# A streaming encoder layer on eight cores: two layer-norm products, the residual adds and one feed-forward unit's halves take other places in the order

## The diff under test

The product for the layer norm's mean moves on TensorE from the end of step k = 1 of the woven loop to step k = 2 behind `weigh(0)`, and that for the variance from the end of step 2 to step 3 behind `run(11)`. ScalarE's `conv_root` (logarithm, exponential, table load) moves behind the copy of turn 6, and VectorE's four `conv_scaled` move later. VectorE adds residual tile j ahead of the low half of tile j - 1, where it made the low half of tile j right after its add. The sixth feed-forward unit (W_GU + 5) gets its high half ahead of the norm's root on ScalarE, and its low half ahead of the wait for that root on VectorE; both were made inside the gate loop.

```diff
--- before.py
+++ after.py
@@ -846,18 +846,17 @@
             for k in range(4):
                 if k == 2:
                     weigh(0)
+                    pe.wait_ge(run_evac, AHEAD)
+                    pe.wait_ge(ln_sum, 1)
+                    column_mean(bank(7)[:, 0:W], ones_c, ssum[:, 0:W]).then_inc(ln_mean, 1)
                 run(AHEAD + 2 * k)
+                if k == 3:
+                    pe.wait_ge(ln_added, 3)
+                    column_mean(bank(7)[:, 0:W], ones_c, ln_squares(0)).then_inc(ln_var, 1)
                 turn(2 * k)
                 run_high(AHEAD + 2 * k + 1)
                 turn(2 * k + 1)
                 run_low(AHEAD + 2 * k + 1)
-                if k == 1:
-                    pe.wait_ge(run_evac, AHEAD)
-                    pe.wait_ge(ln_sum, 1)
-                    column_mean(bank(7)[:, 0:W], ones_c, ssum[:, 0:W]).then_inc(ln_mean, 1)
-                elif k == 2:
-                    pe.wait_ge(ln_added, 3)
-                    column_mean(bank(7)[:, 0:W], ones_c, ln_squares(0)).then_inc(ln_var, 1)
                 score((2 * k + 2, 2 * k + 3))
             weigh(1)
             run_high(13)
@@ -1175,10 +1174,10 @@
             for k in range(4):
                 if k == 2:
                     take_high(0)
-                elif k == 3:
-                    conv_root()
                 pack_high(AHEAD + 2 * k)
                 copy_turned(2 * k)
+                if k == 3:
+                    conv_root()
                 if k == 2:
                     for i in range(FT):
                         ln_square(i)
@@ -1244,7 +1243,7 @@
                 act.activation(tmp[:, j % 2, 0:W], xo(j), ACT.Square).then_inc(sq1, 1)
                 if j == 1:
                     highs(W_GU + 3, W_GU + 4)
-            highs(W_GU + 4, W_GU + 5)
+            highs(W_GU + 4, W_GU + 6)
             act.wait_ge(ffn_sum, 1)
             act.activation(rstd[:, 0:W], bank(BANKS[7])[:, 0:W], ACT.Ln, bias=RMS_EPS).then_inc(ffn_log, 1)
             act.wait_ge(ffn_log, 1)
@@ -1258,7 +1257,8 @@
                     highs(W_GU + 2 * f + 4, W_GU + 2 * f + 5)
                 act.wait_ge(prod_done, f + 1)
                 act.activation(p_hi[:, f, :], tmp[:, f % 3, 0:W], ACT.Copy).then_inc(phi, 1)
-                highs(W_GU + 2 * f + 5, W_GU + 2 * f + 6)
+                if f:
+                    highs(W_GU + 2 * f + 5, W_GU + 2 * f + 6)
 
 
             act.preload_act_table_set(LOG_EXP)
@@ -1573,13 +1573,10 @@
                         vs = v[0:DEC, VT - 1, :]
                         dve.scalar_tensor_tensor(out=vs, in0=vs_low, scalar=rcol[0:DEC, VT - 1:VT], in1=vs,
                                                  op0=ALU.mult, op1=ALU.add).then_inc(vs_ready, 1)
+                    pack_low(AHEAD + 2 * k)
                     if k == 3:
                         conv_scaled(0)
                         conv_scaled(1)
-                    pack_low(AHEAD + 2 * k)
-                    if k == 3:
-                        conv_scaled(2)
-                        conv_scaled(3)
                     some_taps(PAIR_TAPS)
                     if k == 1:
                         ln_total()
@@ -1590,6 +1587,8 @@
             normalize(8)
             normalize(9)
             take_low(1)
+            conv_scaled(2)
+            conv_scaled(3)
             conv_swish(0)
             conv_swish(1)
             evacuate(13)
@@ -1656,13 +1655,16 @@
                 else:
                     dve.wait_ge(att_even, j // 2 + 1)
                 dve.tensor_tensor(xo(j), bank(BANKS[j])[:, 0:W], xo(j), ALU.add).then_inc(x1_done, 1)
-                f_low(j)
+                if j:
+                    f_low(j - 1)
                 if j in (4, 6):
                     lows(W_GU + (j - 4) // 2, W_GU + (j - 4) // 2 + 1)
+            f_low(KD - 1)
             for j in range(KD):
                 add_square(j, j % 2, sq1, sq1_added)
                 if j in (1, 4):
                     lows(W_GU + 2 + j // 4, W_GU + 3 + j // 4)
+            lows(W_GU + 4, W_GU + 6)
             dve.wait_ge(ffn_root, 1)
 
             def prod_low(f):
@@ -1677,7 +1679,8 @@
                 dve.tensor_tensor(t, g_bank, rstd[:, 0:W], ALU.mult).then_inc(gate_scaled, 1)
                 if f:
                     prod_low(f - 1)
-                    lows(W_GU + 2 * f + 2, W_GU + 2 * f + 4)
+                    if f > 1:
+                        lows(W_GU + 2 * f + 2, W_GU + 2 * f + 4)
                 dve.wait_ge(silu_done, f + 1)
                 link(dve.tensor_tensor(t, t, rstd[:, 0:W], ALU.mult))
                 dve.wait_ge(unit_done, W_GU + 2 * f + 2)
```

## The program it belongs to

```python
z = rmsnorm(x, g_mix) @ w_in                    # q, k, v (8 heads x 64) and u (2 x 512)
o_attn = softmax(q k^T / 8 + bias, own chunk and 8 before) @ v
y = depthwise_conv31(a * sigmoid(g)) + b_dw     # u = (a, g)
o_conv = silu(layernorm(y, ln_g, ln_b))         # mean and variance over 512 channels
x = x + concat[o_attn, o_conv] @ w_out
h = rmsnorm(x, g_ffn)
x = x + (silu(h @ w_gate) * (h @ w_up)) @ w_down   # 22 gate/up tiles of 128 columns
y = rmsnorm(x, g_final)
```

## The kernel as it stood

| | before |
|---|---|
| median of 3 runs | 392.37 us |
| the profiled execution's own time | 389.18 us |
| its span on the slowest core (core 3) | 387.4 us |
| spans of the 8 cores | 382.8 to 387.4 us |
| mean granted TensorE clock by core | 0.990 to 0.996 |
| TensorE (PE) busy | 373.4 us, 96% |
| VectorE (DVE) busy | 239.2 us, 62% |
| ScalarE (ACT) busy | 216.8 us, 56% |
| GpSimd (POOL) busy | 103.7 us, 27% |

### Profiler output for the unedited kernel

One profiled execution on the slowest core, in us unless ns is written; L12 is line 12 of the kernel. 1 busy time (PEld: TensorE's weight loads), 2 busy tenths in 40 slices (PEclk: granted clock), 3 DMA queues, 4 the chain that ended last, 5 costly groups with the idle time before them and its releaser, 6 DMA issues.

```text
span 387.4 us, 7212 instructions; the slowest of 8 cores (382.8 to 387.4 us)
## 1 busy us (share of the span) xinstructions
PE 373.4 (96%) x2910; PEld 353.6 (91%) x2910; DVE 239.2 (62%) x458; ACT 216.8 (56%) x374; POOL 103.7 (27%) x75
## 2 busy tenths in 40 slices
PE   8899999999998999999979999999999999999992
PEld 7799877899987898999879999999999999999992
DVE  4779999996874867736759545435435553354523
ACT  4496598774654885463765544544455554445431
POOL 1001201122013010000025554354344344443420
PEclk9999999999999999999998999999999999999998
DMA  7996769976976889655363565555555556566512
GB/s 177 326 314 199 217 85 288 251 169 125 276 209 162 191 199 318 176 136 194 103 225 108 171 200 176 187 192 167 190 188 175 198 174 200 187 211 211 183 42 110
DMA packets 23656, 73.73 MB, mean 190 GB/s; under 512 B 3492, under 2 KB 4132, under 8 KB 23496
## 3 DMA queue, kind: packets, MB, share of 16 engines
q1 hardware_dynamic: 19304, 58.06, 47.5%
q0 software_dynamic: 4032, 14.68, 16.5%
q10 hardware_dynamic: 288, 0.53, 0.4%
HBM read 71.07 MB, written 2.45 MB: 190 GB/s over the span
## 4 chain that ended last, share of the span: by engine, by line
PE 85%; ACT 4%; DVE 4%; DMA 4%; issue 1%; POOL 1%; SPq 1%; DVEq 0%; POOLq 0%
PE s_psum L574 9%; PE s_psum L575 9%; PE s_psum L582 9%; PE a_psum L574 7%; PE a_psum L582 7%; PE a_psum L575 7%; PE c_psum L574 6%; PE c_psum L575 6%; PE c_psum L582 6%; DMA gains_xu<-x_u 2%; PE s_psum L746 2%; PE s_psum L688 2%; PE s_psum L690 2%; PE s_psum L689 2%; PE s_psum L771 2%; DMA w_raw<-w_units 2%
## 5 line engine op out<-in xcount | busy, mean ns | idle before, releaser
L496 POOL TENSOR_TENSOR w_lo<-w_raw,w_hi 128x1024 fp32r<-128x1024 f32 x32 | 79.5, 2483 | 126.5 <-ACT w_hi L965 126.5
L965 ACT ACTIVATE w_hi<-w_raw 128x1024 fp32r<-128x1024 f32 x81 | 85.3, 1055 | 28.4 <-DMA w_raw<-w_units 28.2
L1296 DVE TENSOR_TENSOR w_lo<-w_raw,w_hi 128x1024 fp32r<-128x1024 f32 x49 | 61.5, 1255 | 32.9 <-ACT w_hi L965 32.9
L574 PE MATMUL s_psum<-f_hi,w_hi 128*128 128x260 f32 x160 | 39.3, 283 | 0.0
L575 PE MATMUL s_psum<-f_lo,w_hi 128*128 128x260 f32 x160 | 39.1, 283 | 0.0
L515 POOL DMA_DIRECT2D w_lo<-w_units x14 | 12.4, 888 | 89.3 <-ACT w_lo L970 74.4
L1343 DVE SCALAR_TENSOR_TENSOR y<-u,cst,y 128x256 f32<-128x256 f32 x72 | 30.3, 479 | 0.5
L575 PEld LDWEIGHTS s_psum<-f_lo,w_hi 128*128 128x128 f32 x160 | 30.3, 189 | 0.0
L574 PEld LDWEIGHTS s_psum<-f_hi,w_hi 128*128 128x128 f32 x160 | 30.3, 189 | 0.0
L574 PE MATMUL a_psum<-a_hi,w_hi 128*128 128x256 f32 (+3 forms) x104 | 27.8, 299 | 0.0
L575 PE MATMUL a_psum<-a_lo,w_hi 128*128 128x256 f32 (+3 forms) x104 | 26.8, 289 | 0.0
(11 more groups left out here) (284 smaller groups left out, 1006.8 us busy)
## 6 DMA issues: line engine op xcount, KB each, us to landing
w_raw<-w_units SPq DMA_DIRECT2D x81, 512.0 KB, 3.4
w_hi<-w_units POOLq DMA_DIRECT2D x14, 512.0 KB, 8.9
w_lo<-w_units POOLq DMA_DIRECT2D x14, 512.0 KB, 8.1
comb<-band_bias SPq DMA_DIRECT2D x16, 320.0 KB, 7.1
xh<-x_h SPq DMA_DIRECT2D x4, 482.0 KB, 8.8
xt_halo<-x_t SPq DMA_DIRECT2D x1, 1536.0 KB, 11.6
cache<-cache_kT SPq DMA_DIRECT2D x1, 1024.0 KB, 7.5
cache<-cache_v SPq DMA_DIRECT2D x1, 1024.0 KB, 12.7
```

The costliest lines, as they stand in the source:

```text
L496: pool.tensor_tensor(w_lo[:, n % SLOTS, :], w_raw[:, n % SLOTS, :], w_hi[:, n % SLOTS, :].bitcast(F32), ALU.subtract).then_inc(lo_done["po ...
L574: pe.matmul(out, wh, hi(k), start=start and k == kts[0], stop=False)
L965: act.activation(w_hi[:, n % SLOTS, :], w_raw[:, n % SLOTS, :], ACT.Copy).then_inc(hi_done, 1)
L1296: dve.tensor_tensor(w_lo[:, n % SLOTS, :], w_raw[:, n % SLOTS, :], w_hi[:, n % SLOTS, :].bitcast(F32), ALU.subtract).then_inc(lo_done["dve ...
```

## On the chip

The kernel now needs 1.4% less time.

| | before | after |
|---|---|---|
| median of 5 runs | 392.37 us | 385.01 us |
| ratio, 95% interval | | 0.9855 [0.9813, 0.9897] |
| the profiled execution's own time | 389.18 us | 387.74 us |
| its span on the slowest core | 387.4 us (core 3) | 385.9 us (core 1) |
| spans of the 8 cores | 382.8 to 387.4 us | 380.8 to 385.9 us |

A second measurement of the same kernel gave 385.35 us and 0.9869 [0.9818, 0.9919]. The profiled execution was the slowest of the five after. In it core 1 was 4.7 us behind the median of the cores ahead of anything that the change touches: TensorE waited 2.7 us there for v to be copied out of PSUM, and the half clock level followed.

What follows compares the result with a forecast made beforehand. TensorE, busy for 96% of the span, was taken to bound the kernel, so each wait removed shortens it nearly in full. Terms 3.1 + 1.1 + 1.0 = 5.2 us take 392.37 to 387.2 us, range 384.3 to 390.7.

Steps and rivals of the forecast that it cites:

- The sixth unit's term: Sixth feed-forward unit on TensorE: 2.2 us wait for its high half plus 1.6 less 0.7, so 3.1 us saved.
- The new wait for GpSimd's low half of the seventh unit: Seventh feed-forward unit: GpSimd's 2.48 us low half was to make TensorE wait about 0.7 us.
- The clock's share: Sixth feed-forward unit: clock at half level after the stall, estimated at 1.6 us for the whole unit.
- The norm's products: Layer norm's variance and mean products: waits of 1.3 and 0.3 us go, 0.5 us comes back, 1.1 us saved.
- the root between two copies of ScalarE: conv_root between the copies of turns 6 and 7, about 2.1 us in all: next scores wait, 0.5 us back.
- The adds: Residual adds one tile ahead: tiles come some 2 us earlier, TensorE waits less for f_hi and f_lo, 1.0 us saved.
- The strongest way to the other side: Turn 7's copy behind the root delays scores 8, 9 and later turns, clock falls: 396.4 us; slower by over 1%: 0.05.

## Looking back

### Why the prediction was right, and where its terms were off

The forecast was 387.2 us, 5.2 us less, in a range of 384.3 to 390.7. Measured were 385.01 us and a ratio of 0.9855 [0.9813, 0.9897], that is 5.7 us less on 392.37 us (4.0 to 7.3). TensorE bounds the kernel, busy for 96% of its span, and the change takes away three of its few waits and puts only shorter ones in their place. The main cause is that TensorE no longer waits 2.2 us for the sixth feed-forward unit's high half. With only this unit's high and low halves made ahead of the norm's root, the kernel took 386.30 us against 389.23 (ratio 0.9921 [0.9892, 0.9951], 3.1 us less). With only the layer norm's products moved it took 387.74 us (0.9967 [0.9952, 0.9983], 1.3 us less), with only the adds moved 388.76 us (0.9986 [0.9958, 1.0015]).

That TensorE's waits bound the time here was right. From the second scores to the eighth feed-forward unit the cores took 106.3 us in the mean before and 101.3 us after, 5.0 us less: 2.8 us in the fifth to seventh unit, 1.9 us in the scores and 0.35 us behind the adds. Forecast were 3.1, 1.1 and 1.0. So the sum came out partly because a term that was too small and one that was too large made up for each other.

The sixth unit's term was 2.2 us of wait plus 1.6 us of half clock less 0.7 us of a new wait, 3.1 us. The mechanism is shown, the sizes vary by core. The span between the starts of the fifth and the sixth unit fell from 5.44 to 3.07 us on every core. The half level was there on four of eight cores only, and cost 1.4 to 1.6 us. The new wait for GpSimd's low half of the seventh unit is 0.4 us and not 0.7. Together that is 2.0 us on a core that had kept its clock and 3.5 us on one that had not.

The clock's share is shown on the cores, not in the time. With nine small products in the wait and nothing else changed, the granted clock stayed at 1.00 on all eight cores and the sixth unit took 2.97 us, where it had taken 4.30 to 4.49 on four of them. But that kernel took 388.95 us against 389.23 (0.9990 [0.9969, 1.0011]): by this interval, keeping the clock alone gives at most 1.2 us, and perhaps nothing, of the 1.6 us that the sum had for it. In the three kernels that kept the wait of 2.2 us (the one before, the one with the norm's products moved and the one with the adds moved), 13 of 24 cores fell from 2.4 to 1.2 GHz, for 3.4 us each. The Trainium skill, "TensorE: Matmul & The Clock Gate", "HAM oscillation — how this bites in real kernels", describes such a pattern in another kernel: behind waits for DMA of about 3 to 5 us its products start at the lower clock. The traces here agree with the pattern, and show it behind a shorter wait of 2.2 us.

The norm's products were forecast to give 1.3 + 0.3 - 0.5 = 1.1 us, which was too small. The stretch of the scores fell from 30.2 to 28.3 us on every core, 1.9 us. The 0.5 us that the root between two copies of ScalarE was to cost measured 0.2 us, a wait of the scores for the copied `pT`. For the rest, the sum counted little more than the named waits (1.3 and 0.2 us in the trace). From the product ahead of each of the two column sums to the one behind it, TensorE took 1.12 and 2.23 us before (core 3), and 0.55 and 0.57 us after, 2.2 us less.

The adds, now one tile ahead of the low halves and forecast as 1.0 us, are the term that was furthest off in proportion on the cores. It read the wait of one core, the slowest, as if all had it, and took no new wait into account. From the first feed-forward product to the third unit the cores took 5.72 to 7.60 us before and 6.03 to 6.05 after: the two with the latest weights gain 1.1 and 1.6 us, the mean gains 0.35. The core with the earliest loses 0.3 us, a new wait for the seventh tile's low half (0.32 us between two products where it was 0.12), which now stands behind a weight unit's low half and the last add. What reached the time with the adds alone, 0.5 us less between 1.6 less and 0.6 more, does not rule out the 1.0. The old order carried a late landing of the last output-projection weights through all eight adds; the new one takes it up within four. What the forecast did not see is what the adds give to the other part. With the sixth unit's halves ahead of the root but the adds as before, this unit took 3.3 us and the seventh 3.45, and with both parts 2.88 and 3.28, 0.6 us less. The sixth unit's low half runs on VectorE beside one of GpSimd's and takes 2.57 us instead of 1.23. Behind the old adds it held up the first gate and with it the seventh unit's halves; behind the new ones it ends before the gate's input is there.

The strongest way to the other side was that a copy behind the root would delay the scores of turns 8 and 9 and all later turns, with a clock fall, 396.4 us. It did not happen. That copy cost the 0.2 us above, once, and no core's clock fell there.

The slowest core sets the time. In the stretch the cores lay 3.3 us apart before (105.0 to 108.3) and 0.1 us after. Half of the forecast sum, the clock fall and the late landings, was a matter of chance per core, and it seems likely that one of eight cores nearly always has some of it. How much of the 5.7 us this is was not isolated.

### What to carry to other kernels

A wait of the bounding engine should be priced on every core of the trace, since a clock fall or a late landing that only some cores show can still set the time of the slowest. Work whose inputs are there belongs ahead of a reduction's root or a table load in the engine's list, into the gap in which this engine waits anyway. In a chain add, high half, low half across two engines, starting the next add ahead of the low half turns a chain that only keeps pace into one that catches up.

### What the runs showed of the hardware

VectorE's subtraction of two SBUF tiles (128x1024) takes 1.23 us alone. Begun while GpSimd ran the same on another tile, it took 2.57 us (with only the sixth unit's halves moved), 2.32 (with the adds moved too) and 2.18 (with the whole change). Each time it ended 1.08 to 1.09 us behind GpSimd's end: nearly all of its work came after GpSimd was done. A 0.43 us subtraction of 128x260 from two SBUF tiles took 2.30 us in the same way and ended 0.29 us behind GpSimd's end, as VectorE's and GpSimd's timelines of core 0 after the change show:

```profile
192.69 2.18 DVE L1296 TENSOR_TENSOR w_lo<-w_raw,w_hi 128x1024 fp32r<-128x1024 f32 x1 [1.73 <-ACT w_hi L964]
...
200.05 2.30 DVE L1672 TENSOR_TENSOR p_lo<-tmp,p_hi 128x260 fp32r<-128x260 f32 x1 [0.15 <-ACT p_hi L1259]
```

```profile
191.39 2.39 POOL L496 TENSOR_TENSOR w_lo<-w_raw,w_hi 128x1024 fp32r<-128x1024 f32 x1 [27.63 <-ACT w_hi L964]
199.66 2.40 POOL L496 TENSOR_TENSOR w_lo<-w_raw,w_hi 128x1024 fp32r<-128x1024 f32 x1 [5.88 <-ACT w_hi L964]
```

The Trainium skill, "SBUF — State Buffer", "SBUF: two separate sides", calls this an exclusive lock on a pair of ports that VectorE, with two SBUF inputs, and GpSimd share. The traces agree, with the numbers above. It is a cause of lost time that the table of waits does not show: it stands in VectorE's busy time, 239.2 us before (core 3) and 247.3 us after (core 1), with the same 458 instructions. Of these, the ones that took over 0.3 us more than is usual for their shape add up to 11.9 us of excess before and 19.9 us after, and 10.6 and 18.6 us of that fell beside a GpSimd instruction.
